# The short sample block moved from the end of a fused encoder layer to its start, with casts straight into the weight ring and a later transpose step

## The diff under test

- The sample becomes t = 0 and has one block; the prompt's tiles become t = 1 to 8. The sample is projected and mixed together with prompt tile 1, and its gate, up and down products use the same weight pieces as those of tile 1, as a group of 64 columns behind each of tile 1's (`gus`) and as a fifth block of `dn`. It has small buffers of its own, most of them laid into the memory of `act`, which tile 1's mixer doesn't use.
- The nine input pieces are cast by DMA straight into ring slots (`load_cast`) and from there stored to `wscr` by SP; POOL waits for a slot to be used and stored before it casts piece 6, 7 or 8. The other pieces are cast to `wscr` as before.
- `mt` moves from the end of the slot one after its block to the slot two after it, behind the first `sc`; the last block's `mt` stands behind the `xt` of the next tile. `dn` is dealt out before `oa`, no more before `mt`.
- `PT`, `xdte`, `xsD` are laid into `xT`, and `sq` into `gn`.

```diff
-    NB = [4] * (NP // 4) + [1]
-    SMP = NT - 1
+    LAST = NT - 1
+    NB = [1] + [4] * (NP // 4)
...
-        PT = [sb(f"PT{i}", [128, 2, 512], BF16) for i in range(2)]
+        PT = [xT[:, 2 * i:2 * i + 2, :] for i in range(2)]
+        xdte = [xT[:, 4 + i, :] for i in range(2)]
+        xsD = [xT[:, 6 + i, :] for i in range(2)]
...
         def mixer_slots(t):
-            nb = NB[t]
+            blocks = ([(0, 0)] if t == 1 else []) + [(t, b) for b in range(4)]
...
-                for st, lag, ix in (("L", 0, None), ("sc", 0, 0), ("ya", 1, None), ("fa", 0, None), ("sc", 0, 1),
-                                    ("bb", 1, None), ("oa", 2, None), ("seg", 0, None), ("st", 1, None),
-                                    ("pv", 0, None), ("gn", 1, None), ("MT", 0, None), ("ob", 2, None),
-                                    ("mt", 1, None)):
+                for st, lag, half in (("L", 0, None), ("sc", 0, 0), ("mt", 2, None), ("ya", 1, None), ("fa", 0, None), ("sc", 0, 1),
+                                      ("bb", 1, None), ("oa", 2, None), ("seg", 0, None), ("st", 1, None),
+                                      ("pv", 0, None), ("gn", 1, None), ("MT", 0, None), ("ob", 2, None)):
...
+        def projections(t):
+            out = [("kvh", t, 0)]
+            tiles = [0, 1] if t == 1 else [t]
+            for st, n in (("z", 2), ("q", 2), ("k", 1), ("v", 1), ("kvo", 1), ("hal", 1), ("x", 4)):
+                for i in range(n):
+                    out += [(st, u, i) for u in tiles if st != "kvo" or u in (0, LAST)]
+                if st == "v":
+                    out.append(("dt", t, 0))
+            return out
...
+                last, left = ms[-1][:1], ms[-1][1:]
+                queue = list(dn)
+                for item in main:
+                    if queue and item[0] in ("dtb", "ya", "pv", "oa"):
+                        ORDER.append(queue.pop(0))
+                    ORDER.append(item)
...
+                ORDER += (interleave(queue, xts) if queue else xts) + last
...
             def load(n):
                 t, w = LOADS[n]
-                if n >= RING:
-                    e.wait_ge(*used(*LOADS[n - RING]))
-                if t == 0:
-                    e.wait_ge(d_conv[w], 16 * len(piece_src(w)[1]))
+                e.wait_ge(*used(*LOADS[n - RING]))
+                if w < P_G:
+                    e.wait_ge(d_store[w], 16)
+                elif t == 1:
+                    e.wait_ge(d_conv[group(w)[0]], 16 * group(w)[1])
...
+            def store(w):
+                piece_here(e, 1, w)
+                e.dma_start(out=wscr_v[w], in_=slots[w % RING][:]).then_inc(d_store[w], 16)
...
+            def load_cast(w):
+
+                n = load_no[(1, w)]
+                if n >= RING:
+                    e.wait_ge(*used(1, LOADS[n - RING][1]))
+                    e.wait_ge(d_store[LOADS[n - RING][1]], 16)
+                for src, lo, hi in piece_src(w)[1]:
+                    e.dma_start(out=slots[n % RING][:, :, lo:hi], in_=src).then_inc(d_first[w], 16)
...
+                        if t == 1:
+                            for w in range(1, RING):
+                                load_cast(w)
+                            e.dma_start(out=wdt[:], in_=wv[:, :, 1536:1544]).then_inc(d_wdt, 16)
+                            for w in range(RING, P_G):
+                                load_cast(w)
+                            e.dma_start(out=wout[:], in_=wo_).then_inc(d_wout, 16)
+                            for w in range(P_G, NPC):
+                                convert(w)
...
+                    if t == 1:
+                        if i == 0:
+                            e.wait_ge(dve_hts, 2)
+                        pt = bank(claim([rot["gu"] % 8], ("gus", i), 2))
+                        rot["gu"] += 1
+                        for up in range(2):
+                            sl = slots[slot_of(t, P_G + 2 * i + up)]
+                            for jj in range(2):
+                                o = (2 * up + jj) * 64
+                                for kc in range(8):
+                                    m = e.matmul(pt[:, o:o + 64], sl[:, kc, cols(jj)], hTs[:, kc, :], start=kc == 0,
+                                                 stop=kc == 7)
+                            m.then_inc(pe_gus, 1)
...
                     for f in range(22):
-                        m = e.matmul(pt[:, 0:256], act_b[:, f, b * 128:(b + 1) * 128],
-                                     slots[slot_of(t, P_D + 3 * dq + f // 8)][:, f % 8, :], start=f == 0, stop=f == 21)
+                        w_ = slots[slot_of(t, P_D + 3 * dq + f // 8)][:, f % 8, :]
+                        if b < 4:
+                            m = e.matmul(pt[:, 0:256], act_b[:, f, cols(b)], w_, start=f == 0, stop=f == 21)
+                        else:
+                            m = e.matmul(pt[0:64, 0:256], act_s[:, f, :], w_, start=f == 0, stop=f == 21)
```

More of the change, by code:

```diff
@@ L100, in build, with sample @@
         act_b = sb("act", [128, 22, 512], BF16)
+        act_s = sb("act_s", [128, 22, 64], BF16)
+        hTs = sb("hTs", [128, 8, 64], BF16)
+        hbS = sb("hbS", [128, 1024])
+        sg_s = sb("sg_s", [128, 2, 64])
+        free_b = act_b[:].rearrange("p a b -> p (a b)")
+        taken = [0]
+        def sample(*dims):
+            n, o = int(np.prod(dims)), taken[0]
+            taken[0] += n
+            ap = free_b[:, o:o + n]
+            return ap if len(dims) == 1 else ap.rearrange("p (a b) -> p a b", b=dims[1])
+        decay_s = sample(2048).bitcast(F32).rearrange("p (h l) -> p h l", h=8)
+        MT_s, xT_s, UPP_s, UQ_s = sample(8, 128), sample(8, 128), sample(8, 128), sample(4, 128)
+        xb_s, UZ_s, kT_s = sample(1024), sample(512), sample(256)
+        Vt_s = sample(260).rearrange("p (b g d) -> p b g d", b=2, g=2)
+        Upre_s = sample(8, 132)
         UPP = sb("up", [128, 8, 512], BF16)
@@ L149, in ln_small, with ix, nd, rows @@
             return {n_: sb(f"{k}_{n_}", [128, w]) for n_, w in (("st", 12), ("mv", 2), ("ve", 1), ("rstd", 1), ("nmr", 1))}
-        ln1 = [ln_small(f"l1{i}") for i in range(4)]
-        ln2 = [ln_small(f"l2{i}") for i in range(4)]
+        ln1 = [ln_small(f"l1{i}") for i in range(5)]
+        ln2 = [ln_small(f"l2{i}") for i in range(5)]
+        def ix(t, b):
+            return b if t else 4
+        def nd(t):
+            return 5 if t == 1 else 4
+        def rows(t, b):
+            return hb[t % 2][b] if t else hbS
+        def cols(b):
+            return slice(b * 128, (b + 1) * 128)
+        def x_of(t, kc, b):
+            return xT[:, kc, cols(b)] if t else xT_s[:, kc, :]
+        def up_of(t, c, b):
+            return UPP[:, c, cols(b)] if t else UPP_s[:, c, :]
+        def pre_of(t):
+            return Upre if t else Upre_s
+        def decay_of(t):
+            return decay if t else decay_s
+        def MT_of(t, par):
+            return MT[par] if t else MT_s
+        def e_of(t, k, b):
+            n8 = nd(t if t else 1) * 8
+            o = k * n8 + 8 * ix(t, b)
+            return edt[:, o:o + 8]
         banks = [es.enter_context(nc.psum_tensor(f"bank{2 * i}", [128, 1024], F32)) for i in range(4)]
@@ new lines, in norm2 @@
+        def norm2(t):
+            return [(t, b) for b in range(4)] + ([(0, 0)] if t == 1 else [])
+        ORDER = [("xb", 0, 0), ("xb", 1, 0), ("ini", 0, 0), ("xt", 0, 0)] + [("xt", 1, c) for c in range(4)]
+        left = []
+        for t in range(1, NT + 1):
+            side = list(left)
+            if t > 2:
+                for n, (u, b) in enumerate(norm2(t - 2)):
+                    side.insert(min(len(side), 2 * n + 1), ("la", u, b))
+                side += [("lb", u, b) for u, b in norm2(t - 2)]
+            if t > 1:
+                side += [("ht", t - 1, c) for c in range(8)]
+                if t == 2:
+                    side += [("hts", 0, 0), ("ha", 0, 0)]
+                side += [("ha", t - 1, 0)]
+            proj = projections(t) if t < NT else []
@@ L250, in build @@
             ORDER += interleave(proj, side, 1) if proj else side
             conv = []
-            if t < NT:
+            for u in ([0, 1] if t == 1 else [t] if t < NT else []):
                 for c in range(9):
[L254 to L263, removed]
+                    conv += [("cv", u, c)] if c < 8 else [("halo", u, 0)]
+                    conv += [("cs", u, c - 1)] if c else []
+            gu = [("gu", t - 1, i) for i in range(11)] if t > 1 else []
+            ORDER += interleave(gu, conv) if gu else conv
@@ L264, in build @@
+            if t + 1 < NT:
+                ORDER.append(("xb", t + 1, 0))
+            dn = [("dn", t - 1, u) for u in range(4 * nd(t - 1))] if t > 1 else []
+            xts = [("xt", t + 1, c) for c in range(4)] if t + 1 < NT else []
             if t < NT:
                 ms = mixer_slots(t)
[L266 to L273, removed]
+                main = [("dta", t, 0), ("dtb", t, 0)] + sum(ms[:-1], [])
```

(76 more changed lines are left out.)

609 lines of the change are left out of this document (313 added, 296 removed).

## What the kernel has to compute

```python
def trunk_layer(x, conv_hist, ssm_state, win_k, win_v, ...):
    proj = x @ w_in                      # [z | x,B,C | dt | q | k | v], 2312 columns
    xbc  = silu(causal_conv4(xbc, conv_hist))
    dt   = softplus(dt_raw + dt_bias)
    y, new_ssm = ssd_scan(xs, dt, -exp(a_log), B, C, ssm_state)   # 8 heads x 64, state 128
    y = gated_rms_norm(y + d_skip * xs, z, ssm_norm_w)
    o = window_attention(q, k, v, win_k, win_v, sinks)            # 8 query heads, 2 KV heads
    h = layer_norm(alpha * x + concat(y, o) @ w_out)
    return layer_norm(alpha * h + (silu(h @ w_gate) * (h @ w_up)) @ w_down), new states

y_prompt = trunk_layer(x_prompt, zeros, zeros, None, None, ...)           # 4096 x 1024
y_sample = trunk_layer(x_sample, state_conv, state_ssm, cache_k, cache_v) #   64 x 1024
# d_model 1024, d_ff 2816; float32 in and out, bf16 products
```

## Baseline

| | before |
|---|---|
| time, median of 3 runs | 1996.18 us (1977.34 to 2008.27) |
| time of the profiled execution | 1977.82 us |
| its span on the slowest core | 1976.7 us (cores 1971.1 to 1976.7) |
| PE busy | 1635.9 us (83%) |
| weight loads of PE | 981.3 us (50%) |
| DVE busy | 950.8 us (48%) |
| ACT busy | 596.9 us (30%) |
| POOL busy | 513.8 us (26%) |

### One profiled run, no edit

One profiled execution on the slowest core, in us unless ns is written; L12 is line 12 of the kernel. 1 busy time (PEld: TensorE's weight loads), 2 busy tenths in 40 slices (PEclk: granted clock), 3 DMA queues, 4 the chain that ended last, 5 costly groups with the idle time before them and its releaser, 6 DMA issues.

```text
span 1976.7 us, 32182 instructions; the slowest of 8 cores (1971.1 to 1976.7 us)
## 1 busy us (share of the span) xinstructions
PE 1635.9 (83%) x11052; PEld 981.3 (50%) x11052; DVE 950.8 (48%) x1516; ACT 596.9 (30%) x948; POOL 513.8 (26%) x529
## 2 busy tenths in 40 slices
PE   2530439999999999999999999999999999879954
PEld 2210215456545654566456645664566446644743
DVE  0060513556375636473656464746474536643320
ACT  1040212333333333334333423342334233422120
POOL 4111103101530154014501450036002700280061
PEclk9855759999999999999999999999999999999977
DMA  9999983551545145624561356235613562455265
GB/s 163 189 154 104 107 88 118 155 147 63 166 165 162 63 161 160 174 63 149 161 184 63 124 175 170 84 121 166 181 60 118 174 187 65 129 164 158 98 216 152
DMA packets 123244, 271.71 MB, mean 137 GB/s; under 512 B 18218, under 2 KB 59434, under 8 KB 122960
## 3 DMA queue, kind: packets, MB, share of 16 engines
q1 hardware_dynamic: 61280, 219.14, 35.4%
q0 software_dynamic: 61808, 50.51, 18.0%
HBM read 284.48 MB, written 39.87 MB: 164 GB/s over the span
## 4 chain that ended last, share of the span: by engine, by line
PE 73%; issue 12%; DVE 6%; POOL 4%; DMA 2%; another core or an unknown queue 1%; ACT 0%; DVEq 0%; SPq 0%; POOLq 0%; ACTq 0%
PE bank L730 31%; PE bank L743 14%; PE bank L564 7%; PE bank L707 6%; PE bank L551 3%; POOL wscr L388 2%; DMA sb_slot<-wscr 2%; PE bank L624 2%; PE bank L622 2%; PE bank L716 1%; DVE sb_l_st L926 1%; DVE sb_gn L1099 1%; PE bank L529 1%; DVE sb_hb L1122 1%
## 5 line engine op out<-in xcount | busy, mean ns | idle before, releaser
L730 PE MATMUL bank<-sb_hT,sb_slot 128*128 128x512 bf16 (+1 forms) x3168 | 639.3, 366 | 32.6 <-DMA sb_slot<-wscr 13.2
L730 PEld LDWEIGHTS bank<-sb_hT,sb_slot 128*128 128x128 bf16 x3168 | 302.2, 100 | 367.8 <-issue 38.6
L743 PE MATMUL bank<-sb_slot,sb_act 128*128 128x256 bf16 x2904 | 355.8, 282 | 23.9 <-DVE sb_act L1137 12.3
L743 PEld LDWEIGHTS bank<-sb_slot,sb_act 128*128 128x128 bf16 x2904 | 289.0, 101 | 74.7 <-issue 32.7
L1137 DVE TENSOR_TENSOR sb_act<-sb_sgf,bank 128x512 bf16<-128x512 f32 (+1 forms) x198 | 124.9, 640 | 321.5 <-PE bank L730 292.4
L902 ACT ACTIVATE sb_sgf<-bank 128x512 f32<-128x512 f32 (+1 forms) x198 | 111.0, 562 | 474.4 <-PE bank L730 406.1
L991 DVE SCALAR_TENSOR_TENSOR sb_F<-sb_pre,sb_cf,sb_F 128x512 f32<-128x512 bf16 (+1 forms) x216 | 235.8, 1095 | 15.1
L564 PE MATMUL bank<-sb_xT,sb_slot 128*128 128x512 bf16 (+1 forms) x864 | 185.0, 370 | 20.7 <-DMA sb_slot<-wscr 19.4
L400 POOL TENSOR_TENSOR sb_hb<-sb_hb,sb_cf 128x1024 f32<-128x1024 f32 x66 | 164.4, 2490 | 22.8 <-PE bank L716 20.6
L402 POOL TENSOR_TENSOR sb_hb<-sb_hb,sb_cf 128x1024 f32<-128x1024 f32 x66 | 161.8, 2452 | 9.5
L1145 DVE SCALAR_TENSOR_TENSOR sb_hb<-sb_hb,bank 128x256 f32<-128x256 f32 x132 | 55.3, 419 | 192.9 <-PE bank L743 191.9
(11 more groups left out here) (150 smaller groups left out, 1707.6 us busy)
## 6 DMA issues: line engine op xcount, KB each, us to landing
sb_slot<-wscr SPq DMA_DIRECT2D x351, 512.0 KB, 4.2
sb_hb<-x SPq DMA_DIRECT2D x32, 512.0 KB, 8.1
y<-sb_hb POOLq DMA_DIRECT2D x32, 512.0 KB, 4.7
sb_slot<-wscr SPq DMA_DIRECT2D x36, 384.0 KB, 4.9
sb_hT<-x POOLq DMA_DIRECT2D x32, 256.0 KB, 8.5
wscr<-w_gate POOLq DMA_DIRECT2D x11, 512.0 KB, 88.4
wscr<-w_up POOLq DMA_DIRECT2D x11, 512.0 KB, 93.1
wscr<-w_down POOLq DMA_DIRECT2D x8, 512.0 KB, 75.0
```

The lines of the kernel that those rows point to most:

```text
L730: m = e.matmul(pt[:, 0:T], sl[:, kc, jj * 128:(jj + 1) * 128], hT[:, kc, 0:T], start=kc == 0, stop=kc == 7)
L743: m = e.matmul(pt[:, 0:256], act_b[:, f, b * 128:(b + 1) * 128], slots[slot_of(t, P_D + 3 * dq + f // 8)][:, f % 8, :], start=f == 0, stop ...
```

## A guess before measuring

PE was taken to bound the kernel between about 300 and 1880 us, the sample alone at the end. Sum: 1977 - 89 (end) + 31 (first tile) + 8 (start) - 15 (`mt`) = 1912 us, range 1880 to 1948.

## Timing with the edit

Change in run time: +1.8%.

The changed kernel takes 2019.72 us (median of 4 runs, 2013.40 to 2022.69) against 1986.76 us before (4 runs, 1976.29 to 2008.27): it is slower, ratio 1.0176 with a 95% interval of 1.0129 to 1.0224. The prediction was 1912 us. The profiled execution took 2022.69 us; its cores span 1988.1 to 2021.6 us, where all cores of the kernel before lay between 1971.1 and 1976.7. Two things are thus to be explained: why even the quickest core lost time, and why two cores, 4 and 5, lost some 25 us more. Ratios leave out executions in which all four cores of a die were slower at a lower clock, two of the experiments' in all (1932.63 and 2018.06 us).

A forecast was written before the change was run, and what follows sets the result against it.

The forecast's parts named there:

- the end: Last two steps and what follows: the sample's work leaves, the second norm and store take its place; 89 us off.
- the first tile's extra products: Tile 1, where PE is full: 352 products of 64 columns, 22 us, and 88 down products, 9 us; 31 us added.
- the start: First 300 us, where PE mostly waits: the sample's mixer block needs a slot after POOL is free; 8 us added.
- `mt`: Tile periods: placed later, it waits less for `gn`; 15 of 23.5 us taken off, since other mixer waits move up.
- the wait for POOL's norm: Start: PE's longest wait, 69.8 us at the first `mt`, ends on `gn`, which needs POOL, busy issuing every cast first.
- The strongest way to the other side: Start: casts of pieces 6 to 8 hold up later casts, 70 us more, `mt` gives nothing: 1995 us; no own chance.
- The second norm: End: tile 8's four blocks on POOL make 26 us, some 6 beside the last products, plus about 6 for the store.
- the sample's stretch at the end: After tile 7's last down products near 1880 us: 97 us serve the sample; with norm and store instead, 71 us less.
- its projections and mixer: Steps 7 and 8: the sample's projections and mixer leave them, an estimated 18 us of PE time off.
- Down products of 94 in 10 us: Tile 1: rate used to price the sample's 88 added down products at 9 us.
- the 64-column products: Tile 1: 352 added products at about 62 ns each at full clock, 22 us, taken from row 1910.

## Review

### Why the prediction was wrong, point by point

The prediction was 1912 us, faster by 3.3%; measured was 2019.72 against 1986.76 us, slower by 1.8% (1.3 to 2.2). It was a sum of four terms on 1977 us: the end 89 us shorter, the first tile's extra products 31 longer, the start 8 longer, `mt` 15 shorter. On the quickest core, without the stretch at lower clock, they measured 78 shorter, 23 longer, 57 longer and 14 longer. The start is thus 49 us off and `mt` 29, both because an order of issue was not followed to its end; the end is 11 off, and the first tile errs by 8 the other way. With their tenths these come to 1993.6 us, and to that core's 1988.1 less the 5.5 by which the core compared spans less than 1977. Two other cores lost some 25 us more to a lower clock, and they set the time.

**Main cause: the start.** The prediction allowed 8 us, saying that the sample's projection and mixer fall into a stretch in which PE idles anyway. The first gate product came 57 us later, at 390.1 in place of 333.2 us. Not the sample's work did this, but a 12 KB store of its conv rows: its source shares memory with the first gated product, so DVE waits for it, and POOL issues it after all its casts, at 206.9 us, behind which it landed 69.3 us later. PE stood still for 142.4 us, where it had stood for 69.8, and most of the mixer of the first tile ran after the casts instead of beside them. With memory of its own for these rows, and the store where it was, the first gate product came at 322.2 us and the kernel took 1953.71 us, six of its cores about 70 us less than those of the changed kernel; with the store issued by SP at 83.9 us and the memory shared, it came at 327.9 us. The step that failed is the one that read only the wait for POOL's norm from the trace of before, and did not ask which new waits the sample's outputs bring when they are written beside the casts. The strongest way to the other side was looked for in the casts of pieces 6 to 8, which wait for slots; that way would have lengthened the start by another 70 us. The size was near, the mechanism was not: with the direct casts kept as they are, the start is as short as before.

The Trainium skill, "DMA: Bandwidth & Descriptors", section "SWDGE vs HWDGE vs iDMA", says that software and hardware descriptor generation feed different queues inside each DMA engine, between which the engine takes turns. The runs agree in that SP's store, issued during the casts, landed within 52 us and held nobody up, where POOL's took 69.3 us. They do not show the turns themselves.

**`mt` a step later.** The prediction took 15 us off, since PE would wait less for `gn`. Over five tile periods the wait rose from 18.3 to 31.0 us and the periods from 1014.4 to 1028.6 us. The end of the slot after the block and the second place of the next slot are neighbours: only one `sc`, 1.3 us, lies between. In the same edit the down product of 2.4 us that stood before `mt` was dealt out behind it. With the down product before `mt` again, as the single edit, the wait fell to 3.0 us and the five periods to 987.5 us; the whole kernel took 1942.00 us, with the wait of 142.7 us at the start still in it, 54 us less on cores at full clock. The place by itself is a gain: with own memory for the conv rows and the product before `mt` in both, the five periods took 1011.5 us with `mt` at its old place and 988.0 at its new one. So the forecast direction belonged to the new place, and the measured one to the product moved away; the diff shows that word, and the prediction did not price it. Part of the gain is clock: with both causes taken away 14.3 us less busy time for the same products than in the changed kernel, at a mean granted clock of 0.99 in place of 0.98.

**The end.** 89 us were forecast for the last two steps and what follows; 78 came off (5.3 in the sixth period, in which the loss at `mt` stands too, and 72.4 from the last tile's first gate product on). The second norm was sized short: behind the last down product come 40.7 us and not 26, since a block takes 9.0 us on POOL, not the 6.5 us of the sum, with the issue of its store and waits for ACT in it, and none of it ran beside the last products, where 6 us were taken off for that. So the sample's stretch at the end, 94.5 us on the core compared, shrank by 54 and not by 71, and its projections and mixer gave the other 24, where 18 were forecast.

**The first tile's extra products.** 31 us were forecast; the stretch grew by 23.2 us on a core at full clock, the `mt` loss included, and by 22.4 (201.6 to 224.0) with own memory for the conv rows and `mt` as it was before. Down products of 94 in 10 us held. The term that was sized too large is that of the 64-column products: they took 29 ns each, 10 us in all, and not 62 ns and 22 us. The 62 ns were read from products of 128 columns that waited for their weights at the end.

**The clock of two cores.** Not foreseen at all. In the profiled execution two cores of one die ran at 0.81 from about 360 to 520 us and ended 18 to 34 us later than the others; the time is that of the slowest core, and each of the four executions had such cores. With own memory for the conv rows, it was the same: six cores at 1920.8 to 1928.1 us, two at 1954.8 and 1956.5. With the conv rows and the order of the down products both mended, the profiled cores lay between 1870.4 and 1877.2 us. The kernel before had such a pair in 2 of 14 executions. What decides whether, and which, cores get that clock was not tested and stays open.

With both causes taken away the kernel took 1881.38 us, ratio 0.9478 (0.9436 to 0.9519), below the 1912 us forecast. No one term makes that difference. On a core of 1877.2 us the start is 3 us shorter and not 8 longer, the first tile 16 longer and not 31, the five periods 26 shorter where `mt` was to give 15, and the end 81 shorter and not 89; the rest is the 5.5 us named above.

### What to carry to other kernels

When work moves to another time, list its small output transfers too, and ask of each what queue it is in, what stands ahead of it there, and who reuses its source. A stage moved "a step later" is worth what now runs between producer and consumer: count that in us on both engines' orders, above all when the filler is dealt out by a rule that the same edit changes. Cut the span at marks that both kernels have; here five numbers told the end's gain from two losses that a total hid. And compare cores at the same clock: 25 of the changed kernel's microseconds belong to two cores of eight.

### What the runs showed of the hardware

- A store of 12 KB issued on POOL's queue behind casts of 384 and 512 KB took 69.3 us to land, as long as the 256 KB loads behind it (66.9 to 70.8); a state store of 256 KB on the same queue took 2.4 us once the casts had ended. In the run with the store on SP, loads of 512 KB issued by SP while the casts flowed landed in 23.5 us (median), casts of 512 KB issued by POOL in the same 50 us in 77.8.
- On cores 4 and 5 the granted clock stood at 0.81, neither of the two levels 1.2 and 2.4 GHz, through dense products, and one product took 437 ns where the same took 379 ns on core 1. The Trainium skill, "TensorE: Matmul & The Clock Gate", part 1, section "Seeing it yourself", describes a peak-current limit of 13/16 of the clock that takes a whole die once three of its cores run dense products, and holds while the load lasts. 13/16 is 0.8125, so the level agrees; the rest doesn't: two cores of the die had it, while the other two ran the same products at 1.00 (400 to 450 us) and ended with those of the other die (1991.2 and 1996.7 us). It left the two after about 160 us, and in the equally dense gate products of the next tile (645 to 705 us) they ran at 1.00. In the kernel before all eight cores ran such products at 1.00 (340 to 400 us).
